# A hybrid RWKV-7 and RG-LRU decoder layer on eight cores: which engine empties the matmul banks of the own stages, which engine scales the token tiles, and a new order of the steps

## What was changed

In the own stages three casts out of the matmul banks go from VectorE to ScalarE: the second half of `TAUP` (step `ta` 1), the propagator `PTP` (step `pp`), and the centred output `YT` (step `pm`). The scaling of the token tiles of stages 2 and 3 (step `x`), 8 tiles of 2048 columns and the sample tile, goes from ScalarE to VectorE, as it was in stages 0 and 1. Two waits are added on VectorE (in `b2`, and in the fifth step of `sb`). The numbers by which the plan is made are new: almost every entry of `LANES`, a lane of its own for the tiles of stage 1, `AHEAD`, `STAY`, `SWITCH`, and some durations in `worklist()`.

```diff
-LOAD, SWITCH = 1.29, 1.085
+LOAD, SWITCH = 1.29, 2.3114
...
-AHEAD = 1.0369
+AHEAD = 1.1485
...
-STAY, TURN = 0.0756, 0.11
+STAY, TURN = 0.0, 0.11
...
 LANES = {
-    "xs": (0.4532, 12.1526), "z0": (-3.0931, -1.7013), "lora0": (-1.497, -1.7966), "kk0": (-2.6338, -0.9608), "cl0":
...
+    "x1": (-2.5589, -2.1624), "xs": (0.6155, 11.7349), "z0": (-2.9813, -1.2075), "lora0": (-1.7801, -1.866), "kk0":
...
-    z0 = LANES["z0"][0]
...
-    rows += [(z0 + i / 32, st) for i, st in enumerate(xstage(1) + [("z24", 1), ("zl", 1)] + [("st", i) for i in range(5)])]
+    x1 = xstage(1) + [("z24", 1), ("zl", 1)] + [("st", i) for i in range(5)]
+    rows += [(LANES["x1"][0] + (LANES["x1"][1] - LANES["x1"][0]) * i / len(x1), st) for i, st in enumerate(x1)]
...
-        op(of("qa"), "D", 0.5, *am1, free)
+        op(of("qa"), "D", 0.34, *am1, free)
...
-            op(of("h", ch), "D", 0.55, (of("h", ch), "P"), (of("b2"), "A"), (of("h0"), "A"))
+            op(of("h", ch), "D", 0.51, (of("h", ch), "P"), (of("b2"), "A"), (of("h0"), "A"))
...
-            op(of("po"), "D", 1.9, (of("pn"), "D"), (of("rs"), "D"), (of("bos"), "D"))
+            op(of("po"), "D", 1.5, (of("pn"), "D"), (of("rs"), "D"), (of("bos"), "D"))
...
# program_act
                 act.activation(out=rstd[0:m, c:c + 1], in_=tq1[0:m, c:c + 1], func=AF.Exp, scale=-0.5).then_inc(s("xr"), 1)
-                if p >= 2:
-                    act.wait_ge(s("xr"), xi + 1)
-                    act.activation(out=dst[0:m, :], in_=src[0:m, :], func=AF.Identity,
-                                   scale=rstd[0:m, c:c + 1]).then_inc(s("xn"), 1)
...
-            elif k == "ta" and st[3] == 0:
+            elif k == "ta" and (full or st[3] == 0):
+                g = st[3]
                 act.wait_ge(*filled(st))
-                act.copy(out=TAUP[u][:, :, 0:4, :], in_=ps(st)[:].rearrange("p (w a m) -> p w a m", w=2, m=64)).then_inc(
+                act.copy(out=TAUP[u][:, :, g * 4:(g + 1) * 4, :], in_=ps(st)[:].rearrange("p (w a m) -> p w a m", w=2, m=64)).then_inc(
                     empty(st), 1)
+            elif k == "pp" and full:
+                act.wait_ge(*filled(st))
+                act.copy(out=PTP[u], in_=ps(st)[:].rearrange("p (a m) -> p a m", m=64)).then_inc(empty(st), 1)
...
             elif k == "pm":
                 f = fu(p, st[2])
                 act.wait_ge(s("ort"), f)
+                for i, c in enumerate(parts(p)):
+                    act.wait_ge(*filled(st, i))
+                    act.copy(out=YT[:, c], in_=ps(st, i)[:, 0:c.stop - c.start]).then_inc(empty(st, i), 1)
                 for i in range(len(parts(p))):
                     act.wait_ge(*emptied(st, i))
...
# program_dve
-            elif k == "x" and p < 2:
+            elif k == "x":
                 t, xi = st[2], num(*st)
+                m, dst, c = (128, xn[:, t, :], xi % 8) if t < 4 else (NS, xn[:, 0, :], 0)
                 dve.wait_ge(s("xr"), xi + 1)
-                dve.tensor_scalar(out=xn[:, t, :], in0=XT[t], scalar1=rstd[:, xi:xi + 1], scalar2=None,
+                dve.tensor_scalar(out=dst[0:m, :], in0=XT[xload[st][0]][0:m, :], scalar1=rstd[0:m, c:c + 1], scalar2=None,
                                   op0=ALU.mult).then_inc(s("xn"), 1)
...
+                if n >= 2 and FULL[before(p, hp, 2)[0]]:
+                    dve.wait_ge(*emptied(("rt",) + before(p, hp, 2)))
...
-            elif k == "ta" and st[3] == 1:
+            elif k == "ta" and st[3] == 1 and not full:
...
-            elif k == "pp":
+            elif k == "pp" and not full:
...
+                    if hp:
+                        dve.wait_ge(s("ort"), fu(3, hp - 1) + 1)
...
-            elif k == "pm":
-                for i, c in enumerate(parts(p)):
-                    dve.wait_ge(*filled(st, i))
-                    dve.tensor_copy(out=YT[:, c], in_=ps(st, i)[:, 0:c.stop - c.start]).then_inc(empty(st, i), 1)
```

More of the change, by code:

```diff
@@ L225, in worklist @@
             else:
-                op(st, "S", 5, *([(("x", p, t - 1), "A")] if t else [(("x", 1, 3), "D"), (("x", p - 1, 3), "A")]))
-                op(st, "A", 4.7, (st, "S"), (("xt", p, 15) if t == 4 else ("xt", p - 1, 15), "P"), table="E")
+                op(st, "S", 5, (("x", p, t - 1) if t else ("x", p - 1, 3), "D"))
+                op(st, "D", 1.25, (st, "A"))
+                op(st, "A", 2.7, (st, "S"), (("xt", p, 15) if t == 4 else ("xt", p - 1, 15), "P"), table="E")
         for k in range(16):
             st = ("xt", p, k)
-            op(st, "P", 0.225, (("x", p, k // 4 if p == 0 else 3), "AD"[p < 2]), banks=[("p", 1, 1, [(st, "D")])])
+            op(st, "P", 0.225, (("x", p, k // 4 if p == 0 else 3), "D"), banks=[("p", 1, 1, [(st, "D")])])
             op(st, "D", 0.4 + 0.2 * (p == 0), (st, "P"))
         if p == 3:
-            op(("xts", 3), "P", 0.4, (("x", 3, 4), "A"), banks=[("p", 1, 1, [(("xts", 3), "D")])])
+            op(("xts", 3), "P", 0.4, (("x", 3, 4), "D"), banks=[("p", 1, 1, [(("xts", 3), "D")])])
             op(("xts", 3), "D", 0.32, (("xts", 3), "P"))
@@ L318, in worklist @@
         for g in range(2):
-            pe(of("ta", g), 0.24, "DA"[g == 0], (0.48, 0.6)[g], (of("lx", 5, 0), "A"), (of("wv"), "A"), chain_done, (of("ta", g - 1), "P"))
-        ta = [(of("ta", 0), "A"), (of("ta", 1), "D")]
-        pe(of("pp"), 0.26, "D", 0.6, *ta, (of("tk", 0), "A"))
+            pe(of("ta", g), 0.24, "A" if full or g == 0 else "D", 0.48 if full or g == 0 else 0.6, (of("lx", 5, 0), "A"), (of("wv"), "A"), chain_done, (of("ta", g - 1), "P"))
+        ta = [(of("ta", 0), "A"), (of("ta", 1), "A" if full else "D")]
+        pe(of("pp"), 0.26, "A" if full else "D", 0.48 if full else 0.6, *ta, (of("tk", 0), "A"))
         if full:
@@ L328, in worklist @@
         for ch in range(NCH):
-            op(of("h", ch), "P", 0.11, *([(of("h0"), "A"), (of("pp"), "D")] + ta if ch == 0 else [(of("h", ch - 1), "D")]),
+            op(of("h", ch), "P", 0.11, *([(of("h0"), "A"), (of("pp"), "A" if full else "D")] + ta if ch == 0 else [(of("h", ch - 1), "D")]),
                banks=[("c", 1, 1, [(of("h", 7), "D")])] if ch == 0 else [])
-            op(of("h", ch), "D", 0.55, (of("h", ch), "P"), (of("b2"), "A"), (of("h0"), "A"))
+            op(of("h", ch), "D", 0.51, (of("h", ch), "P"), (of("b2"), "A"), (of("h0"), "A"))
         st = of("lc")
@@ L347, in worklist @@
             op(of("ye"), "A", 0.48, (of("y"), "P"), (of("po", back=1), "D"))
-            pe(of("pm"), 1.07 if samp else 0.94, "D", 0.68 if samp else 0.61, (of("ye"), "A"), (of("sb", 4), "D"), ring="m", n=1 + samp)
-            op(of("pm"), "A", 0.54, (of("pm"), "D"))
+            pe(of("pm"), 1.07 if samp else 0.94, "A", 1.3 if samp else 1.05, (of("ye"), "A"), (of("sb", 4), "D"), ring="m", n=1 + samp)
             done = [(of("rs"), "D")]
@@ L372, in worklist @@
                    (("xts", 3), "D"))
-                op(st, "D", (2.35, 1.15, 2.35, 2.35, 2.35)[i], (st, "S"), (of("sb", i - 1), "D"), (("sy", 3, hp - 1), "S"))
+                op(st, "D", (2.35, 1.15, 2.35, 2.35, 2.35)[i], (st, "S"), (of("sb", i - 1), "D"), (("sy", 3, hp - 1), "S"),
+                   *([(("po", 3, hp - 1), "D")] if i == 4 else []))
             op(of("sy"), "S", 8, (of("sb", 4), "D"))
     return w
-AHEAD = 1.0369
+AHEAD = 1.1485
 WARM = 0.5
-STAY, TURN = 0.0756, 0.11
+STAY, TURN = 0.0, 0.11
 WHOLE = {"x", "xt", "xts", "st", "z24", "z", "lz", "rg", "lg", "me", "kks", "bos", "pm", "pv", "sb", "sr"}
```

## What the kernel has to compute

```python
h = rmsnorm(x, norm_g)
z = h @ w_in
z_sh, z_rg, z_lx, z_lg, z_m = split(z)
zs = z_sh + rwkv_mu * (z_prev - z_sh)
r, k, v = zs[..., :C], zs[..., C:2 * C], zs[..., 2 * C:3 * C]
...
# S_t = S_{t-1} diag(decay_t) + (S_{t-1} a_t) b_t^T + v_t k_t^T ;  y_t = S_t r_t
y, s_wkv_new = wkv7_scan(r4, decay.reshape(hs), k4, v4, -kk, kk * a4, s_wkv)
mu = jnp.mean(y, axis=-1, keepdims=True)
var = jnp.mean(jnp.square(y - mu), axis=-1, keepdims=True)
y = (y - mu) * lax.rsqrt(var + GN_EPS)
y = y * ln_x_g + ln_x_b
y = y + jnp.sum(r4 * k4 * r_k, axis=-1, keepdims=True) * v4
y_r = (y.reshape(B, T, C) * jax.nn.silu(z_rg)) @ w_out_rwkv
...
xc = sum(conv_w[j] * xpad[:, j:j + T] for j in range(CONV_W)) + conv_b
hseq, h_last = rg_lru(xc, gx, ga, lru_lambda, h_lru)
y_g = (hseq * jax.nn.silu(z_lg)) @ w_out_lru
merged = jax.nn.sigmoid(m_r) * y_r + jax.nn.sigmoid(m_g) * y_g
out = x + merged @ w_out
# y_prompt, y_sample = rmsnorm(out, final_norm_g), and the new states
```

## Baseline

| | before |
|---|---|
| median of 3 runs | 1718.2 us |
| lowest to highest | 1715.28 to 1721.08 us |
| the profiled execution | 1716.33 us |
| its span, slowest core | 1715.3 us |
| spans of the cores | 1702.9 to 1715.3 us |
| PE busy | 1619.9 us (94%), x23071 |
| DVE busy | 1105.3 us (64%), x2349 |
| ACT busy | 1053.2 us (61%), x1918 |
| granted TensorE clock, mean of each core | 0.986 to 0.991 |

### Its profile

The page is one execution under the profiler, slowest core; times in us unless marked ns, Lnnn a source line. Parts: engine busy times, 40 slices in busy tenths (PEclk is TensorE's granted clock), DMA queues, the critical chain, the costliest instruction groups (busy, mean ns, idle before and its releaser), DMA issues.

```text
span 1715.3 us, 60494 instructions; the slowest of 8 cores (1702.9 to 1715.3 us)
## 1 busy us (share of the span) xinstructions
PE 1619.9 (94%) x23071; PEld 997.2 (58%) x23071; DVE 1105.3 (64%) x2349; ACT 1053.2 (61%) x1918; POOL 89.5 (5%) x173
## 2 busy tenths in 40 slices
PE   6898899889999999999999999999899999999997
PEld 3454555555556666666666666666566666666443
DVE  4656786677677779898989898988732222222433
ACT  4589789988888777777777777786621111111222
POOL 2000000000000000000000000000011111100000
PEclk9899999999999999999999999999999999999999
DMA  9632221220121232414242424243366655543442
GB/s 251 96 74 77 39 40 39 79 39 15 27 40 27 40 64 46 89 46 90 49 90 50 91 47 95 41 94 64 80 99 102 105 100 100 100 75 53 171 155 101
DMA packets 73921, 132.16 MB, mean 77 GB/s; under 512 B 42917, under 2 KB 43150, under 8 KB 70366
## 3 DMA queue, kind: packets, MB, share of 16 engines
q0 software_dynamic: 24512, 72.91, 25.8%
q1 hardware_dynamic: 49134, 55.39, 10.6%
HBM read 187.59 MB, written 13.67 MB: 117 GB/s over the span
## 4 chain that ended last, share of the span: by engine, by line
PE 79%; issue 7%; ACT 7%; DVE 6%; DMA 1%; DVEq 0%; ACTq 0%; SPq 0%
PE pb L1053 26%; PE pb L1265 12%; PE pb L1275 6%; PE pb L1306 6%; PE pb L977 4%; PE pb L1135 3%; PE pb L1154 2%; PE pb L1115 2%; PE pb L1141 2%; PE pb L1095 1%; PE pb L1173 1%; PE pb L1203 1%; PE pb L1011 1%; DVE s_ARENA L1930 1%; PE pb L997 1%
## 5 line engine op out<-in xcount | busy, mean ns | idle before, releaser
L1053 PE MATMUL pb<-s_hTB,s_WB 128*128 128x264 bf16 (+1 forms) x2304 | 391.6, 312 | 5.0 <-issue 1.8
L1053 PEld LDWEIGHTS pb<-s_hTB,s_WB 128*128 128x128 bf16 x2304 | 202.9, 98 | 109.8 <-issue 22.5
L1581 ACT ACTIVATE s_ARENA<-pb 128x347 f32<-128x347 f32 (+1 forms) x90 | 41.3, 459 | 284.0 <-PE pb L1265 284.0
L1265 PE MATMUL pb<-s_hTB,s_WB 128*128 128x347 bf16 (+1 forms) x1440 | 214.8, 311 | 0.4 <-DVEq L1649 0.4
L1988 DVE TENSOR_TENSOR s_ARENA<-pb,s_ARENA 128x347 f32<-128x347 f32 (+1 forms) x96 | 49.8, 519 | 245.7 <-PE pb L1275 244.7
L1053 PE MATMUL pb<-s_HA,s_WB 128*128 128x512 bf16 x768 | 201.1, 391 | 0.1
L1265 PEld LDWEIGHTS pb<-s_hTB,s_WB 128*128 128x128 bf16 x1440 | 140.7, 98 | 71.5 <-issue 0.9
L1452 ACT CAST s_ARENA<-pb 128x512 bf16<-128x512 f32 x192 | 108.3, 584 | 40.2 <-PE pb L1136 39.2
L774 POOL DMA_DIRECT2D s_WB<-w_in x106 | 56.2, 530 | 1357.1 <-PE pb L1053 1101.2
L1275 PE MATMUL pb<-s_HA,s_ARENA 128*128 128x347 bf16 (+1 forms) x768 | 115.7, 311 | 0.0
L1135 PEld LDWEIGHTS pb<-s_ARENA 64*64 64x64 bf16 x1536 | 74.7, 106 | 66.1 <-issue 64.1
(11 more groups left out here) (271 smaller groups left out, 3247.0 us busy)
## 6 DMA issues: line engine op xcount, KB each, us to landing
s_WB<-w_in POOLq DMA_DIRECT2D x106, 512.0 KB, 5.4
s_ARENA<-rows SPq DMA_DIRECT2D x80, 128.0 KB, 3.8
s_hTB<-xprev SPq DMA_DIRECT2D x8, 1024.0 KB, 12.9
s_ARENA<-xown SPq DMA_DIRECT2D x8, 1024.0 KB, 5.6
s_hTB<-xown SPq DMA_DIRECT2D x8, 1024.0 KB, 6.0
yp<-s_hTB SPq DMA_DIRECT2D x16, 512.0 KB, 2.7
s_ARENA<-wout POOLq DMA_DIRECT2D x11, 512.0 KB, 6.4
s_ARENA<-swkv SPq DMA_DIRECT2D x8, 512.0 KB, 6.1
```

The costliest lines, as they stand in the source:

```text
L1053: i = pe.matmul(ps(key, m)[:, 0:c.stop - c.start], lhsT=wt[:, kc, :], rhs=HT[p // 2][:, kc, first + c.start:first + c.stop], start=(kc == ...
L1265: i = pe.matmul(ps(st, h)[:, 0:c.stop - c.start], lhsT=wt[:, kc, :], rhs=hTB[:, kc, c], start=(kc == 0), stop=(kc == 15))
```

## Forecast, written ahead of the run

The prediction took TensorE to bound the kernel in the own stages, with room also in stages 0 and 1. From 1718 us it subtracted 9 us for the token tiles and 3 us for the casts: 1706 us, range 1690 to 1721 us.

## Timing with the edit

The changed kernel took 1719.98 us (median of 19 runs), the kernel before 1716.79 us (19 runs). Not only the slowest core is longer: the mean span of the eight cores is 1710.6 us over 17 runs of the changed kernel, and 1707.4 and 1707.2 us over 14 and 13 runs of the kernel before on two chips. The two profiled executions don't show this. Their mean spans are 1709.0 us before and 1708.5 us after, so the one before was some 2 us longer than is usual for its kernel and the one after some 2 us shorter. A difference of a few us between two stage sums of the profiles is therefore not resolved. They are read here for where time moved within the span.

The account below looks back on a forecast made before the run.

Parts of the forecast that it names:

- "no gain" on the new places: Stages 0 and 1: new places can give or take several microseconds; no gain was put on them.
- the 12 us that VectorE gets: Token tiles of stages 2 and 3, prepared during stages 0 and 1: VectorE gains 9 x 1.316 = 12 us of work.
- the 31 us that ScalarE gets: Own stages: the moved casts put about 31 us on ScalarE and take 33.5 us off VectorE.
- TensorE bounds the own stages and has 1.8 us per 100 us left: Own stages: TensorE busy 98.16 of 100 us from 1000 us, so about 11 us can be won over six stretches.
- The balance of VectorE and ScalarE returns 3 us of the 11 us in the own stages: Own stages: moved casts bring both engines to some 83 us per 100 us, returning perhaps 3 us.
- The price of one cast: Own stages: each moved cast is 0.1 us shorter on ScalarE, on the chain ending in the state steps.
- Half of ScalarE's relief of 18 us by the token tiles, 9 us: Stages 0 and 1: ScalarE loses 18.0 us of token tiles; half, 9 us, counted as shorter TensorE waits.
- The merge and the output projection are untouched: Merge and output projection, after the own stages: claimed untouched by the change, with no term in the sum.
- The way to a slower kernel: a longer ScalarE queue makes chain steps wait: Own stages: extra 0.5 us in each of 16 unit steps would give 1726 us; chance of slower by over 0.3%: 0.16.

## Afterwards

### Why the prediction was wrong

The forecast was 1706 us with a range of 1690 to 1721 us and a chance of 0.66 of faster. The time, 1719.98 us, lies in the range, but the kernel became slower (1.0028) where it was to become 12 us faster. Two terms of the sum failed.

**The main cause of the kernel being slower, and not level, is a wait at the start that the new places made.** In TensorE's useful time, its busy time without the matmuls that have no use (mean of six cores), the changed kernel wins 10.6 us between 100 and 400 us. In the first 100 us it loses 8.3 us, because the new places put the first lora step early and TensorE stands 5.7 to 10.7 us before it for the transfer of its weights. With only these weights requested earlier, and no other difference, the kernel took 0.9992 of the time before instead of 1.0028, which is about 6 us less. The kernel before with the new places alone has the same wait, of 7.5 to 10.6 us, and with the tiles' move alone it has none. The prediction put "no gain" on the new places, and no loss, and did not look at where they put the first steps. This term, put at nothing, is the step that turned a level kernel into a slower one.

**The second failure is that the sum priced what each move takes off one engine and nothing of what it puts on the other.** With the weights early the kernel is level, so most of the 12 us is still missing. The 9 us for the token tiles had no term for the 12 us that VectorE gets, and the 3 us for the casts none for the 31 us that ScalarE gets. With the order held, TensorE's waits for the engine that got the work became 8.7 and 12.9 us longer. The new order shortens these waits again but brings the wait at the start, and where the rest of the forecast gain went in it isn't settled.

**Step by step.**

- *TensorE bounds the own stages and has 1.8 us per 100 us left.* Right. From 600 to 1100 us its useful time is 489.2 of 500 us before and 490.2 us after. The Trainium skill, in "Perfetto Trace Analysis", section "Optimization Strategies", says to optimize the engines that block the critical path when the matmul engine is idle waiting for them. The traces agree from the other side: VectorE, the fullest helper, fell from 89.16 to 84.96 us in the stretch from 1000 us, and TensorE, busy 98 us there, went from 98.16 to 98.42 us.
- *The balance of VectorE and ScalarE returns 3 us of the 11 us in the own stages.* Wrong. With the three casts moved and the old order held, the kernel became 0.8% slower (1.0083), and TensorE's useful time from 600 to 1100 us fell by 9.6 us. The price of one cast was right (two of the three take 0.58 to 0.59 us on ScalarE and 0.68 to 0.69 us on VectorE), but its worth also depends on what stands ahead of it in its engine's list. From 600 to 1200 us TensorE's waits for VectorE fell from 2.9 to 1.6 us, and its waits for ScalarE rose from 2.3 to 15.2 us, among them 5.2 us for the copy of the centred output and 3.0 us for the cast of `TAUP`. In the changed kernel the waits for ScalarE are back at 2.9 us, and it won 1.0 us of useful time from 600 to 1100 us, no more.
- *Half of ScalarE's relief of 18 us by the token tiles, 9 us, comes back in stages 0 and 1.* Half right: the relief comes back, but the sum left out its price. With the tiles moved and the old order held, ScalarE's busy time from 100 to 500 us fell from 350.5 to 331.0 us and TensorE's waits for ScalarE from 14.0 to 7.1 us. That is 7 of the 9 us. But TensorE's waits for VectorE rose from 3.0 to 11.7 us, because tiles of 1.3 us now stand in VectorE's list among the casts and state steps that TensorE needs. Its useful time there went from 345.4 to 343.0 us, and the kernel became 0.35% slower (1.0035). In the changed kernel both are short, 8.0 us for ScalarE and 1.3 us for VectorE. So the gain of 10.6 us up to 400 us came from the move and the new order together. Neither alone had it: from 100 to 400 us the new places alone gave 251.9 us of useful time and the tiles' move in the old order 255.4 us, against 257.8 us before.
- *The merge and the output projection are untouched.* Right. From the first weight load of the merge to the last of the output projection it is 446 us on the cores of both kernels. The stretch from 1100 to 1300 us lost 2.8 us of useful time. Whether this comes from the order or from the casts on ScalarE is open.
- *The way to a slower kernel: a longer ScalarE queue makes chain steps wait.* The mechanism exists, as the casts' move alone shows, but isn't what slowed the changed kernel, where TensorE waits for ScalarE 2.9 us from 600 to 1200 us. The prediction had ScalarE rise to 83 us per 100 us in the own stages; it was at 76.28 us in the stretch from 1000 us. The changed kernel loads ScalarE's function tables 94 times instead of 119 (core 0), 25 x 1.283 = 32 us less, and with 31 us of casts more and 18 us of tiles less that makes 19 us less; measured were 20.6 us less (1053.2 to 1032.6 us, slowest cores). What the fewer loads are worth in time was not tried. The Trainium skill, "ScalarE: Activation LUTs", section "What ACT_TABLE_LOAD costs", has about 1283 ns for the load, which the traces show to the digit; to this it adds a drain of about 1380 ns, which no run here shows apart.

**How the parts add up.** The two moves with the old order cost 1.0083 x 1.0035 = 1.0118, if they add, which wasn't tried. The changed kernel is at 1.0028, so the new order is worth about 0.9%, some 15 us, given the moves, and would be worth 0.36% more without its wait at the start. It mends what the moves break. These places don't serve another assignment: the new places and constants alone, with the plan computed for the old assignment, took 1.0797 of the time before, and with the tiles' move but not the casts' 1.0414.

**What stays open.** The best order for the old assignment wasn't searched, so whether the moves are worth anything in the end isn't settled. The two profiled executions don't contain the slowing: with the useful times of all stretches added the changed kernel is about 2 us ahead (10.6 + 1.2 + 1.0 - 8.3 - 2.8), it starts the merge 0.6 us earlier, and its mean span is 0.5 us shorter. Over the runs its mean span is 3.2 to 3.4 us longer. The places of gain and loss are repeated by other kernels: with the places alone TensorE has 48.7 us of useful time in the first 100 us, and with the weights early it has 266.6 us from 100 to 400 us and 180.9 us from 1100 to 1300 us. How they add up to the 5 us is not shown.

### What to carry to other kernels

A move of work has two prices. Before pricing it, look in the waits of the bounding engine for the lines that the relief shortens, and then in the list of the receiving engine for the short steps that the moved work will stand ahead of. Here 7 us won on one side were 9 us lost on the other, and the time alone looked as if the relief were worth nothing. When a kernel's order is computed from tuned numbers, the order is the change: compare the first steps of the new order with the landing of each transfer, and test a move of work with the order held, since a new plan for each part can cost 1 to 8% by itself.

### What the runs showed of the hardware

The second of the two transfers of lora weights, 128 KB, took 23.1 to 26.8 us from issue to landing at the start of the changed kernel (eight cores), where core 0's transfer engines were busy 74% of the first 100 us and over 90% of most of the first 45 us. Asked for ahead of two more blocks of the projection it took 16.0 to 16.8 us, and a projection block 24.0 to 26.9 instead of 21.4 to 23.5 us (median of six on each core). Part of the time moved from one transfer to the other, but 4 to 6 us stayed won. A small transfer issued late in a full start was the longest single wait of TensorE in the whole kernel on seven of eight cores, 6.8 to 10.7 us.

The granted clock of the start differs as well (mean of eight cores, as a share of 2.4 GHz, the upper of its two levels; the lower is 1.2 GHz, and such a mean mixes both). In the first 50 us it was 1.00 in the kernel before, 0.92 in the changed kernel with the long wait in that stretch, and 0.97 with the weights early. In the next 50 us it was 0.87 in the kernel before, where TensorE stood 6.8 us up to 54.8 us (core 0), and 0.94 and 0.96 in the other two. The 64 transposes of the second token stage stand in that stretch, and took 311 ns each in the kernel before and 219 ns in the changed one (medians, core 0).
